# The attention chain of a two-layer block, cut into stages in another order

## What was changed

The groups of an attention are cut anew: four for each pair in place of five, with the next pair's scores ahead of this pair's values. ScalarE does the near exponentials first, signals each half, then the sink terms and the far exponentials; TensorE turns each near half as it is signalled, the far part last. The near copy waits for the near turning alone. For the values, V is the stationary operand (64 columns of weights for each head) and the turned weights move, so that the result comes out already turned. 1/sum is spread over the partitions by a product of `rec`, broadcast to 64 columns, with the identity; ScalarE copies it to SBUF, and VectorE multiplies it into the result, straight into `ynear`/`yfar`.

```diff
 def attention(pairs):
-    out = [[] for _ in range(5 * len(pairs) + 4)]
+    out = [[] for _ in range(4 * len(pairs) + 3)]
     for i, (m, q) in enumerate(pairs):
-        for off, kind in enumerate(("sc", "mx", "ex", "tp", "ev", "va", "yn", "ty", "yc")):
-            out[5 * i + off].append((kind, m, q))
+        out[4 * i].append(("sc", m, q))
+        for off, kind in ((0, "va"), (2, "yc")):
+            if i:
+                out[4 * i + off].append((kind,) + pairs[i - 1])
+        for off, kind in ((1, "mx"), (2, "ex"), (3, "rs"), (3, "tp"), (3, "ev")):
+            out[4 * i + off].append((kind, m, q))
+    out[-3].append(("va",) + pairs[-1])
+    out[-1].append(("yc",) + pairs[-1])
     return out
...
 def attention_alone(m):
-    order = ("sc4 sc5 mx4 ex4 mx5 ex5 tp4 ev4 sc6 mx6 va4 yn4 tp5 ev5 ex6 ty4 yc4 sc7 mx7 va5 yn5 tp6 ev6 ex7 ty5 yc5 "
-             "va6 yn6 tp7 ev7 ty6 yc6 va7 yn7 ty7 yc7").split()
+    order = ("sc4 sc5 mx4 ex4 mx5 rs4 tp4 ev4 ex5 sc6 rs5 tp5 ev5 va4 mx6 yc4 sc7 ex6 va5 mx7 yc5 rs6 tp6 ev6 ex7 "
+             "va6 rs7 yc6 tp7 ev7 va7 yc7").split()
...
             def turn_p(m, q):
...
-                w.wait_ge("p_done", number(m, q) + 1)
                 for half in range(2):
+                    w.wait_ge("p_done", 3 * a + half + 1)
                     for b in range(len(near)):
                         k = turn(bank(b0 + 2 * half, b * P, (b + 1) * P), p_[:, half, b * P:(b + 1) * P])
+                k.then_inc(s["pt_mm"], 1)
+                w.wait_ge("p_done", 3 * a + 3)
+                for half in range(2):
                     for b in range(len(far)):
                         o = (len(near) + b) * P
                         k = turn(bank(b0 + 1, (2 * half + b) * P, (2 * half + b + 1) * P), p_[:, half, o:o + P])
-                k.then_inc(s["pt_mm"], 1)
+                if far:
+                    k.then_inc(s["pt_mm"], 1)
+
+                w.wait_ge("yT_done", a - (1 if two_at_a_time(m, q) else 0))
+                w.wait_ge("rec_done", a + 1)
+                for half in range(2):
+                    k = mm(bank(7 - 4 * at, P, 2 * P)[half * HD:(half + 1) * HD, :],
+                           rec[:, a % 2, half:half + 1].to_broadcast([P, HD]), ident[:])
+                k.then_inc(s["rt_mm"], 1)
 
             def values(m, q):
...
                 w.wait_ge("pts_done", a + 1)
-                w.wait_ge("yT_done", a - (1 if two_at_a_time(m, q) else 0))
-                for half in range(2):
-                    for b, kt in enumerate(tiles):
-                        k = mm(bank(7 - 4 * at, half * HD, (half + 1) * HD), pts[buffers_of(m, q)][:, half, b, :],
-                               vals[:, br, kt, half * HD:(half + 1) * HD], b == 0, b == len(tiles) - 1)
+                w.wait_ge("rt_copied", a + 1)
+                for b, kt in enumerate(tiles):
+                    for half in range(2):
+                        k = mm(bank(7 - 4 * at, 0, P)[half * HD:(half + 1) * HD, :], vals[:, br, kt, half * HD:(half + 1) * HD],
+                               pts[buffers_of(m, q)][:, half, b, :], b == 0, b == len(tiles) - 1)
                 k.then_inc(s["pv_mm"], 1)
-
-            def turn_y(m, q):
-                a = number(m, q)
-                w.wait_ge("y_done", a + 1)
-                turn(bank(7 - 4 * pair_of(m, q)[2], P, 2 * P), ysb[0 if q < 4 else 1][:, a % 2, :]).then_inc(s["yt_mm"], 1)
...
             def turned_p(m, q):
...
-                w.wait_ge("pt_mm", a + 1)
+                w.wait_ge("pt_mm", turned_before(a) + 1)
...
-                k = nc.scalar.copy(pts[buffers_of(m, q)][:, :, 0:n, :].rearrange("p h a b -> p h (a b)"), near_scores(b, 0, n * P))
+                for half in range(2):
+                    k = nc.scalar.copy(pts[buffers_of(m, q)][:, half, 0:n, :].rearrange("p a b -> p (a b)"), bank(b + 2 * half, 0, n * P))
                 if far:
+                    w.wait_ge("pt_mm", turned_before(a) + 2)
                     k = nc.scalar.copy(pts[buffers_of(m, q)][:, :, n:n + CTX, :].rearrange("p h a b -> p h (a b)"), far_scores(b))
                 k.then_inc(s["pts_done"], 1)
+                w.wait_ge("rt_mm", a + 1)
+                nc.scalar.copy(over_sum[0 if q < 4 else 1][:, a % 2, :], bank(7 - 4 * at, P, 2 * P)).then_inc(s["rt_copied"], 1)
...
-            def attended(m, q):
+            def reciprocals(m, q):
+
                 a = number(m, q)
-                br, _, at = pair_of(m, q)
-                w.wait_ge("p_done", a + 1)
+                br, _, _ = pair_of(m, q)
+                w.wait_ge("p_done", 3 * a + 3)
+                w.wait_ge("rt_mm", a - 1)
...
+            def attended(m, q):
+
+                a = number(m, q)
+                br, c, at = pair_of(m, q)
+                w.wait_ge("rt_copied", a + 1)
                 w.wait_ge("pv_mm", a + 1)
-                w.wait_ge("yt_mm", a - 1)
-                v.tensor_tensor(ysb[0 if q < 4 else 1][:, a % 2, :].rearrange("p (h f) -> p h f", f=HD),
-                                bank(7 - 4 * at, 0, P).rearrange("p (h f) -> p h f", f=HD), over(rec[:, a % 2, :], HD),
-                                ALU.mult).then_inc(s["y_done"], 1)
+                o = ynear[team_of(m)[1]] if br else yfar
+                v.tensor_tensor(o[:, c, :], bank(7 - 4 * at, 0, P), over_sum[0 if q < 4 else 1][:, a % 2, :], ALU.mult
+                                ).then_inc(s["yT_done"], 1)
```

More of the change, by code:

```diff
@@ L494, in hybrid_dit_peer @@
                ur[:, 2:4, 0:TILES * P].rearrange("p h (a b) -> p h a b", b=P)]
-        ysb = [region(30, 2, P), region(12, 2, P)]
+        over_sum = [region(30, 2, P), region(12, 2, P)]
         xTl = region(0, KD, P)
@@ L524, in hybrid_dit_peer @@
             "qsd_done rqa_done tqa_mm qTa_done rqc_done tqc_mm qTc_done xbs_done zb_done "
-            "yb_done qn_in qf_in t_in y_in s_mm nm_done p_done pt_mm pts_done pv_mm y_done yt_mm yT_done sg_done "
+            "yb_done qn_in qf_in t_in y_in s_mm nm_done p_done pt_mm pts_done rec_done rt_mm rt_copied pv_mm yT_done sg_done "
             "m_evac m_done mt_mm mT_done y_read var_m std_m x_mid ht_mm hT_done hn_done keys_in q_copied "
@@ L577, in number, with turned_before @@
             return DONE["sc", m, q] - 1
+        def turned_before(a):
+            return sum(2 if ORDER[d[1]][1] < LAT else 1 for d in DONE if d[0] == "sc" and DONE[d] <= a)
         def two_at_a_time(m, q):
@@ L1207, in _ @@
                         values(*job)
-                    elif kind == "ty":
-                        turn_y(*job)
                     elif kind == "gp":
@@ L1349, in exponentials @@
                 w.wait_ge("nm_done", a + 1)
-                w.wait_ge("pt_mm", a - (1 if two_at_a_time(m, q) else 0))
-                w.wait_ge("y_done", a - 1)
+                w.wait_ge("pt_mm", turned_before(a - (1 if two_at_a_time(m, q) else 0)))
+                w.wait_ge("rec_done", a - 1)
                 if q == 0:
@@ L1360, in exponentials @@
                 p_ = pr[buffers_of(m, q)]
-                parts = 2 if far else 1
                 for hd in range(2):
                     bias = nm[:, a % 2, hd:hd + 1]
-                    if br:
-                        nc.scalar.activation(sums[:, a % 2, parts, hd:hd + 1], sinks[:, l, 2 * c + hd:2 * c + hd + 1],
-                                             ACT.Exp, bias=bias)
                     k = nc.scalar.activation(p_[:, hd, 0:n], bank(b + 2 * hd, 0, n), ACT.Exp, bias=bias, scale=SCALE,
                                              accum_out=sums[:, a % 2, 0, hd:hd + 1])
-                    if far:
+                    if far or not hd:
+                        k.then_inc(s["p_done"], 1)
+                if br:
+                    for hd in range(2):
+                        x_ = nc.scalar.activation(sums[:, a % 2, 1, hd:hd + 1], sinks[:, l, 2 * c + hd:2 * c + hd + 1],
+                                                  ACT.Exp, bias=nm[:, a % 2, hd:hd + 1])
+                    k = k if far else x_
+                if far:
+                    for hd in range(2):
                         k = nc.scalar.activation(p_[:, hd, n:n + 2 * P], bank(b + 1, hd * 2 * P, (hd + 1) * 2 * P), ACT.Exp,
-                                                 bias=bias, scale=SCALE, accum_out=sums[:, a % 2, 1, hd:hd + 1])
-                k.then_inc(s["p_done"], 1)
+                                                 bias=nm[:, a % 2, hd:hd + 1], scale=SCALE,
+                                                 accum_out=sums[:, a % 2, 2 if br else 1, hd:hd + 1])
+                k.then_inc(s["p_done"], 1 if far else 2)
             def turned_p(m, q):
@@ L1507, in _ @@
                         turned_p(*job)
-                    elif kind == "yc":
-                        turned_y(*job)
                     elif kind == "sg":
@@ L1701, in maxima @@
                     ch.wait()
-                w.wait_ge("p_done", a - 1)
+                w.wait_ge("p_done", 3 * (a - 1))
                 if br:
@@ L1718, in attended @@
```

(19 more changed lines are left out.)

## The program it belongs to

```python
def dense_gqa(q, k, v, sink_g=None):
    s = jnp.einsum('bqkgd,bskd->bkgqs', q, k).astype(jnp.float32) * ATTN_SCALE
    if sink_g is not None:
        s_sink = jnp.broadcast_to(sink_g[None, :, :, None, None], s.shape[:-1] + (1,))
        p = jax.nn.softmax(jnp.concatenate([s, s_sink], axis=-1), axis=-1)[..., :-1]
    else:
        p = jax.nn.softmax(s, axis=-1)
    return jnp.einsum('bkgqs,bskd->bqkgd', p.astype(v.dtype), v)

def peer(h, w_pq, sub_keys, u_tab, v_tab):     # per block of 128 tokens
    ...
        u = jnp.take(u_tab, expert, axis=0)    # 128 experts per token, rows of 1024 floats
        v = jnp.take(v_tab, expert, axis=0)
        a = jax.nn.gelu(jnp.einsum('td,thkd->thk', xb, u), approximate=False) * g
        return jnp.einsum('thk,thkd->td', a, v)
```

## The kernel as it stood

| what | value |
|---|---|
| median of 3 runs | 4892.17 us (4884.93 to 4901.37) |
| the profiled execution | 4876.93 us, span 4875.2 us |
| busy: PE, DVE, POOL, ACT | 69%, 57%, 57%, 17% of the span |
| moved by DMA | 1747.60 MB, mean 358 GB/s |
| granted TensorE clock | 0.803 of full speed |
| chain that ended last, by engine | PE 36%, DMA 28%, issue 12%, DVE 10%, POOL 9%, ACT 4% |

### One profiled run, no edit

The page is one execution under the profiler, slowest core; times in us unless marked ns, Lnnn a source line. Parts: engine busy times, 40 slices in busy tenths (PEclk is TensorE's granted clock), DMA queues, the critical chain, the costliest instruction groups (busy, mean ns, idle before and its releaser), DMA issues.

```text
span 4875.2 us, 48457 instructions
## 1 busy us (share of the span) xinstructions
PE 3343.3 (69%) x15780; PEld 1709.1 (35%) x15780; DVE 2774.5 (57%) x7116; ACT 840.6 (17%) x1947; POOL 2794.1 (57%) x2575
## 2 busy tenths in 40 slices
PE   7778787986667896647775679667789655654433
PEld 4544345442324433224332343343453322321110
DVE  1126666646665656546666663147565666766662
ACT  1112121221211212102211120121121211111100
POOL 0004666546656757656667765214566767777775
PEclk9888888897788898777777779778879877866666
DMA  5759999889999999999999999449999999999998
GB/s 208 254 181 352 392 404 398 312 312 403 348 362 396 362 399 380 409 409 359 394 378 404 407 391 397 157 168 343 374 343 408 375 410 398 402 401 404 403 408 334
DMA packets 502171, 1747.60 MB, mean 358 GB/s; under 512 B 55072, under 2 KB 75808, under 8 KB 501664
## 3 DMA queue, kind: packets, MB, share of 16 engines
q0 software_dynamic: 368640, 1342.34, 70.8%
q1 hardware_dynamic: 115616, 389.05, 20.9%
q10 hardware_dynamic: 17664, 13.11, 0.8%
HBM read 1729.08 MB, written 15.20 MB: 358 GB/s over the span
## 4 chain that ended last, share of the span: by engine, by line
PE 36%; DMA 28%; issue 12%; DVE 10%; POOL 9%; ACT 4%; SPq 0%; POOLq 0%; DVEq 0%; ACTq 0%
PE ps L798 33%; DMA vr<-in_v_tab,idxT 19%; DMA ur<-in_u_tab,idx 5%; POOL ur L757 5%; POOL vr L771 4%; PE ps L801 3%; DVE ur L1820 2%; DVE mx L1697 1%; DMA wring<-in_w_gb 1%; ACT arena L1367 1%; DMA wring<-in_w_pq 1%; DMA wring<-in_w_mod 1%; DMA wring<-in_w_qkv 1%; ACT arena L1370 1%; DVE mx L1695 1%
## 5 line engine op out<-in xcount | busy, mean ns | idle before, releaser
L1820 DVE CUSTOM_DVE_ANT_0 ur<-ur,hn 128x1024 f32<-128x1024 f32 x1280 | 1562.0, 1221 | 848.7 <-DMA ur<-in_u_tab,idx 844.5
L757 POOL DMA_INDIRECT ur<-in_u_tab,idx x1280 | 1408.4, 1100 | 1086.5 <-DVE idx L1903 492.1
L771 POOL DMA_INDIRECT vr<-in_v_tab,idxT x1256 | 1359.5, 1082 | 963.8 <-PE ps L798 392.6
L798 PE MATMUL ps<-vr,spread 128*32 128x512 f32 x5024 | 907.3, 854 | 907.9 <-DMA vr<-in_v_tab,idxT 902.4
L798 PE MATMUL ps<-wring,arena 128*128 128x512 f32 x2272 | 1052.6, 613 | 82.5 <-DMA wring<-in_w_qkv 34.2
L798 PEld LDWEIGHTS ps<-vr,spread 128*32 128x32 f32 x5024 | 183.0, 138 | 1398.7 <-issue 1397.6
L798 PEld LDWEIGHTS ps<-wring,arena 128*128 128x128 f32 x2272 | 431.6, 196 | 632.3 <-issue 570.8
L798 PE MATMUL ps<-wring,hT 128*128 128x256 f32 x1280 | 328.7, 409 | 52.7 <-DMA wring<-in_w_pq 52.7
L801 PE MATMUL ps<-ident,arena 128*128 128x128 f32 x976 | 190.7, 342 | 222.5 <-ACT arena L1370 136.3
L798 PEld LDWEIGHTS ps<-wring,hT 128*128 128x128 f32 x1280 | 258.2, 208 | 163.8 <-issue 68.5
L801 PEld LDWEIGHTS ps<-ident,arena 128*128 128x128 f32 x976 | 143.8, 174 | 313.8 <-ACT arena L1370 158.9
(11 more groups left out here) (178 smaller groups left out, 2813.1 us busy)
## 6 DMA issues: line engine op xcount, KB each, us to landing
wring<-in_w_gb SPq DMA_DIRECT2D x232, 512.0 KB, 6.9
wring<-in_w_pq SPq DMA_DIRECT2D x160, 512.0 KB, 7.3
wring<-in_w_mod SPq DMA_DIRECT2D x96, 512.0 KB, 7.9
wring<-in_w_out SPq DMA_DIRECT2D x80, 512.0 KB, 7.9
wring<-in_w_qkv SPq DMA_DIRECT2D x68, 512.0 KB, 7.2
wring<-in_w_conv SPq DMA_DIRECT2D x60, 512.0 KB, 6.9
ur<-in_u_tab,idx POOLq DMA_INDIRECT x1280
vr<-in_v_tab,idxT POOLq DMA_INDIRECT x1256, 8.9
```

Source lines behind the costliest of these rows:

```text
L757: nc.gpsimd.indirect_dma_start(u, None, u_rows, bass.IndirectOffsetOnAxis(ap=idx[:, at:at + 1], axis=0)).then_inc(landed, 16)
L771: nc.gpsimd.indirect_dma_start(v, None, v_rows, bass.IndirectOffsetOnAxis(ap=idxT[:, pair % 3, i:i + 1], axis=0)).then_inc(landed, 16)
L798: return nc.tensor.matmul(o, lhsT, rhs, start=first, stop=last, skip_group_check=True)
L1820: v.tensor_tensor_reduce(u, u, hn[:], 1.0, 0.0, ALU.mult, ALU.add, dots[:, j % 2, k:k + 1]).then_inc(s["dots_done"], 1)
```

## Forecast, written ahead of the run

The prediction took a chain of engines to pace the attention, DMA elsewhere: about 2.5 us net on 64 pairs, 160 us if all were on the path, perhaps half counting, 80 us. It forecast 4812 us, range 4755 to 4865.

## On the chip

The kernel now needs 2.8% less time.

The changed kernel takes 4752.16 us (median of 4 runs, 4744.35 to 4763.5) against 4891.51 us of the kernel before (4 runs): a ratio of 0.9716, 95% interval 0.9694 to 0.9739, or 139 us less. The span of the profiled execution fell from 4875.2 to 4761.8 us.

A forecast was written before the change was run, and what follows sets the result against it.

The forecast's parts named there:

- twice as large as sized: Values moved behind the next scores, under the maxima: 10 to 12 products at 153 ns each, about 1.6 us a pair.
- a chain over all engines: Attention with context keys: one chain of engines sets the pace, 15.5 us a pair, while DMA falls to 312 GB/s.
- the 7.4 us of TensorE in a period: TensorE products in a 15.5 us period: one pair's values, the next's scores and table products of the steps between.
- the prediction's own sum: Per pair: 1.6 us of values plus 1.2 us of turning and copying, less 0.4 us for 1/sum, net about 2.5.
- the values' own cost hardly matters: Values behind the next scores: twice the moving columns, but two heads side by side, so their own cost hardly matters.
- two heads side by side in 64 columns: Products of the values on TensorE: twice the moving columns, set against two heads side by side in 64 columns each.
- starting to turn early: Turning starts after the first bank's exponential and the near copy overlaps the far turning: about 1.2 us together.
- half of the pairs count: Slices at 157 to 343 GB/s hold perhaps half of the 160 us for 64 pairs with context keys: 80 us.
- The 16 pairs without context keys: Another 16 pairs, without context keys, could give 1 us each.
- 1/sum by a product: Two small products and a copy for 1/sum, in place of one turn and one copy: 0.4 us charged.
- TensorE, waiting for 1/sum: End of each turning: TensorE waits for VectorE's 1/sum, 1.5 us on 80 pairs, about 5010 us; slower had chance 0.06.
- The cut into four groups in place of five: Rival from the follow-up runs: fewer group boundaries are the gain, five groups giving 60 to 120 us back; no chance given.

## Looking back

### Why the prediction was wrong: the values were twice as large as sized

The main cause of the 139 us: the products of the values left the chain that paces the attention, by order and by form together. With both undone (the values ahead of the next scores, and in their old form, with the turned weights stationary and 64 columns of V moving) the kernel took 4870.41 us in place of 4752.16, 118 us more. With the turning in one piece as well, it took 4914.98 us, another 45 us more. The rest of the change, left in that kernel, made it 29 us slower than the kernel before: 118 + 45 - 29 = 134 us. The 5 us to 139 are the difference of two medians of the kernel before (4891.51 and 4886.06 us), taken at different times. In the kernels with the old form the result isn't turned, so that they multiply 1/sum into wrong numbers, and the rows gathered later may be others; with the form alone undone, that is inside the 17 us given below.

- That the attention is paced by a chain over all engines while DMA idles: right where the attention sets the pace. After the change the two slices of the page that carried 312 GB/s carry 338 to 360, with the same bytes, and one period of a pair went from 15.5 to 9.6 us with maxima and exponentials unchanged (the next to 12.1).
- That the 7.4 us of TensorE in a period hold the values of one pair, the scores of the next and the table products of the steps between: partly wrong. The timeline has 4.53 us of values and 2.94 us of scores there; the table products came behind them, beside the maxima.
Together with the turning a pair lost 4 to 6 us where the chain set the pace, not 2.5. With 306 ns a product, 3.2 us in place of 1.6, the prediction's own sum gives about 4.1 us on 32 pairs, 131 us.
- That the values' own cost hardly matters once they stand behind the scores: right there. The old form alone, behind the scores, cost 17 us though TensorE was busy with values for 192.2 us in place of 108.5. Ahead of the scores the same form cost 80 us (4870.41 us against 4790.56 with the new form ahead of the scores). Two changes that each seem small when undone alone covered for each other: short values hurt little on the chain, long ones little beside it.
- That two heads side by side in 64 columns make up for twice the moving columns: right, and more than that. The 20 records of a pair took 1.31 us in place of 2.44 at the full clock, and 2.40 in place of 4.53 at the half. The Trainium skill, TensorEngine Tiling (Array Packing), section "When to Use Tiling", says that with 64 moving columns the two operands may be swapped for twofold column tiling; the trace agrees that this pays, with a factor of 1.9 at either clock.
- That starting to turn early and copying the near part beside the far turning saves about 1.2 us per pair: right. The stretch after the last exponential went from 2.7 to 1.35 us, and with only the turning put back into one piece the changed kernel took 34 us more (45 us with the values undone too); 1.2 us on half of 64 pairs is 38 us.
- That half of the pairs count: a guess that came out about right. In 6 of the 16 groups of four pairs with context keys, three periods fell by 12 to 19 us; in one they did not fall; in the others by 0.6 to 10 us, and how much of that reached the kernel's time isn't shown. The 16 pairs without context keys, which the 80 us left out, gained about 1.1 us a period as well (13.8 us in 12 periods).
- That 1/sum by a product costs 0.4 us per pair: not measured alone, perhaps undersized. 0.4 us on half of 64 pairs is 13 us. The kernel with values and turning undone kept this route, and was 29 us slower than before, but it kept the other small parts of the change too. In the changed kernel the products for 1/sum are 43.2 us busy, 0.54 us for each of 80 pairs.
- That TensorE, waiting for 1/sum, could make the kernel slower: those waits are there, 43.5 us in 36 places, but the kernel became faster. By the timelines about 20 us of them pass before the turned weights are copied, which the next scores wait for anyway, and about 20 us more stand just ahead of a wait for gathered rows.
- The cut into four groups in place of five, a rival for the gain, is none: with five groups the changed kernel took 4739.75 us.

### What to carry to other kernels

When a stage is paced by a chain over several engines, put the next item's first product ahead of this item's last one. Then the length of the last one counts much less: here the old form added 84 us of it on TensorE behind the scores and cost 17 us, and added 96 us ahead of them and cost 80 us. Undo parts alone and together: here two parts cost 38 and 17 us when undone alone and 118 us together. Before a mean is multiplied by a count of products, check the count in one short stretch of the timeline, as one product may leave several records.

### What the runs showed of the hardware

```profile
872.27 1.31 PE L801 MATMUL ps<-ident,arena 128*128 128x128 f32 x10 [1.40 <-ACT arena L1370]
```

  That is 10 records in 1.31 us at a granted clock of 1.00, where 20 records of the new values took the same 1.31 us. So two of them seem to overlap. But each also loads half the columns of weights, and in those stretches the weight loads fell from 2.30 us busy to 1.06; no run separates the two.
- In the chain TensorE falls to the 1.2 GHz level: granted clock 0.50 from 859.5 to 866.8 us in the kernel before, after waits of 1.92 us for the exponentials and 1.38 us for the copies with 1.75 us of turning between them. With old values behind the scores the stretch from 865.5 to 867.9 us ran at 1.00, but the next pair's values, from 875.6 to 880.0 us, at 0.50. The changed kernel's two periods above had 0.82 and 0.58, where the kernel before had 0.61 (851.0 to 866.9 and 866.9 to 882.4 us). The mean over the whole span hardly moved (0.803 to 0.806), and how much of the gain is the clock stays open.
